# Units of a dilated head's attention begin six matmul blocks apart in place of five

## The chip, the cores and the metric

One core of a Trainium2 chip (trn2) runs the kernel. The metric is the device time of one execution in microseconds; before the change it is 1472.88 us, the median of three runs from 1470.65 to 1472.97. Engines are named as in the profile: PE is TensorE (PEld its weight loads), ACT ScalarE, DVE VectorE, POOL GpSimd, SP the engine that issues the loads.

## What is computed

One decoder layer on 512 tokens of width 2048. The input is multiplied by `w_in`; its columns give queries, keys, values and gates of two branches of attention, and two merge gates.

```python
h = jnp.einsum('bsd,de->bse', x, w_in)
(qa, ka, va, gate_a, qb, kb, vb, gate_b, mg_a, mg_b) = jnp.split(h, IN_OFFSETS, axis=-1)
...
qb = apply_rope(qb.reshape(bn, s_len, n_b, B_HEAD_DIM), positions)
kb = apply_rope(kb.reshape(bn, s_len, n_b, B_HEAD_DIM), positions)
...
    o_g, lse_g = dilated_group(qb[:, :, sl], kb[:, :, sl], vb[:, :, sl], window, dilation)
...
wts = jax.nn.softmax(jnp.stack(lses, axis=0), axis=0)
o_b = jnp.sum(wts[..., None] * jnp.stack(outs, axis=0), axis=0).reshape(bn, s_len, B_OUT_WIDTH)
...
merged = jax.nn.sigmoid(mg_a + b_gate[0]) * y_a + jax.nn.sigmoid(mg_b + b_gate[1]) * y_b
out = layer_norm(DN_ALPHA * x.astype(jnp.float32) + sub.astype(jnp.float32), ln_g, ln_b)
```

Branch A is a sliding window with 16 heads. Branch B, the dilated one, has four output heads of width 128; each joins three patterns (windows 128, 512, 2048 with dilations 1, 4, 16) by one softmax over all their scores.

## The kernel before

**Products.** Every float32 product is made of three: each operand is split in a high part and a rest, and high x high, high x rest and rest x high are accumulated in PSUM (`products`, L955). SP loads weights in jobs of 128 x 1024 into a ring of four slots; ACT copies a job to `w_hi` (`high`, L450), POOL subtracts to get `w_lo` (L425), and PE waits for that.

**Blocks.** PE's work is cut into blocks of six matmuls: one bank of PSUM, one job. A loop over the four heads of branch B (`iter_b`) computes for head h a group of q (three tiles, banks 0 to 2, blocks 0 to 23), one of k and the gate (banks 3, 0, 1, 2; blocks 24 to 55) and one of v (blocks 56 to 87). The last two jobs of a group are taken bank by bank, so that the three tiles of q are complete after the blocks 19, 21 and 23. A complete tile is rotated by its positions (`rope`): ACT writes its swapped halves to `shifted`, of which there is one (L507), and DVE multiplies by cosines (L678) and sines (L679, which also frees the bank) and adds (L682). The rotations of q stand on DVE at the blocks 20, 22 and 24 (`ROPE_PLAN`).

**Attention between the blocks.** While head h is projected, the attention of head h - 1 is worked in, in four units of 128 queries. A table says ahead of which block each stage of a unit stands, and every engine walks through the same table in its own queue (`attend`):

- scores: PE multiplies (L979 to L981), DVE masks and takes the row maximum (L704 to L711), ACT takes the exponential with its sum (L464).
- normalise: DVE takes the reciprocal (L719) and scales `probs_b` by it (L723).
- turn_probs: PE transposes (L1015), ACT and DVE copy the result to `probsT` (L474, L738).
- values: PE multiplies by v (L1036), DVE multiplies by the gate (L761).

`probs_b`, the scores' bank and `probsT` are there once, so a unit's stages wait for those of the unit before. In a block an engine does the table's stages first and what else belongs to the block after them; for a rotation on ACT and the conversion of a job (`high`), the swap comes first. `B_PLAN` at L101 is used for the heads 0, 1 and 2, in the projections of the heads 1, 2 and 3. Head 3's attention runs in the merge that follows, by `B_PLAN_MERGE`.

```python
late = (first if first and u == 0 else usual) + (0,)
plan.setdefault(start + late[k], []).append((name, u))
...
B_PLAN = stages([1 + u * 5 for u in range(B_UNITS)], (3, 4, 7))
```

`usual` holds how many blocks the stages normalise, turn_probs and values stand behind a unit's scores.

Of the kernel before, what the change touches and what calls it, by code (L numbers as in the profile page):

```python
# [55 lines left out]
B_JOBS, B_UNITS = 24, 4  # L56
# [26 lines left out]
def unit_b(h): return h * B_UNITS + A_ITERS * A_UNITS  # L83


def stages(starts, usual, first=None):

    plan = {}
    for k, name in ((0, "normalise"), (2, "values"), (1, "turn_probs"), (3, "scores")):
        for u, start in enumerate(starts):
            late = (first if first and u == 0 else usual) + (0,)
            plan.setdefault(start + late[k], []).append((name, u))
    return plan


A_PLAN = stages([u * 3 for u in range(A_UNITS)], (2, 3, 5), (3, 5, 6))  # L100
B_PLAN = stages([1 + u * 5 for u in range(B_UNITS)], (3, 4, 7))  # L101
B_PLAN_MERGE = stages([u * 3 for u in range(B_UNITS)], (1, 2, 4))


# [32 lines left out]
def build(nc, xT, x, pos, w_in, gate_bias, sinks, w_pa, w_pb, w_out, ln_g, ln_b, rope_rows, mask_a_in, mask_b_in, out):  # L137
    with ExitStack() as ctx:
# [303 lines left out]
        def _(act):  # L442
# [40 lines left out]
            def attend(kind, plan, g, first_unit, i):  # L483
                if kind == "a" and g == 0:
                    q_high(i)
                for stage, u in plan.get(g, ()):
                    if stage == "scores":
                        (exps_a if kind == "a" else exps_b)(u, first_unit + u)
                    if stage == "turn_probs":
                        probs_out(kind, u, first_unit + u)  # L490
# [55 lines left out]
            def iter_b(h, first):  # L546
                for g, (job, group, _, bank, _, last, opens, _) in enumerate(B_BLOCKS):
                    if first:
                        attend("a", A_PLAN, g, unit_a(A_ITERS - 1), A_ITERS - 1)
                    else:  # L550
                        attend("b", B_PLAN, g, unit_b(h - 1), h - 1)
                    if last and group < 2 and bank < 3:
# [71 lines left out]
        def _(dve):  # L624
# [146 lines left out]
            def attend(kind, plan, g, first_unit, i, late=False):  # L771

                if kind == "a" and g == 0:

                    nc.vector.tensor_copy(probs_a[:, :, :, 2 * P + 1:2 * P + 3].rearrange("p j v c -> p (j v) c"),
                                          sink_pair[:, bass.ds(i * 4, 4), :]).then_inc(sink_set, 1)
                    dve.wait_ge(sink_set, i + 1)
                    split_q(1, i * 2)
                if kind == "b" and g == 0:
                    dve.wait_ge(mask_b_in_sem, 16)  # L780
                for stage, u in plan.get(g, ()):
                    a = first_unit + u
                    if stage == "scores":
                        (mask_max_a if kind == "a" else mask_max_b)(u, a)
                    elif stage == "normalise":
                        normalise(kind, u, a)
                    elif stage == "turn_probs":
                        probs_rest(kind, u, a)
                    elif stage == "values":
                        gate_out(kind, u, a, i, late)  # L790
# [48 lines left out]
            def iter_b(h, first):  # L839
                for g, (job, group, _, bank, _, last, opens, _) in enumerate(B_BLOCKS):  # L840
                    if first:
                        attend("a", A_PLAN, g, unit_a(A_ITERS - 1), A_ITERS - 1, late=True)
                    else:
                        attend("b", B_PLAN, g, unit_b(h - 1), h - 1)
                    done_group, tile = ROPE_PLAN_FIRST.get(g, (2, 0)) if first else ROPE_PLAN.get(g, (2, 0))
# [100 lines left out]
        def _(pe):  # L946
# [135 lines left out]
            def iter_b(h, first_iter):  # L1082
                for g, (job, group, q, bank, first, last, opens, released) in enumerate(B_BLOCKS):
                    if first_iter:
                        attend("a", A_PLAN, g, unit_a(A_ITERS - 1), A_ITERS - 1)
                    else:
                        attend("b", B_PLAN, g, unit_b(h - 1), h - 1)
                    if opens:
# [107 lines left out]
```

## Time and profile before

| what | value |
|---|---|
| median of three runs | 1472.88 us |
| the profiled execution: its span (the page lists no other time for it) | 1470.0 us |
| PE, PEld busy | 1413.2 us (96%), 1185.8 us (81%) |
| DVE, ACT, POOL busy | 495.4, 484.6, 656.1 us |
| loads: mean rate | 96 GB/s |

The span runs from the first to the last record of the trace; a run's time is the device's. A busy share of PE counts the modelled length of overlapping matmuls, so that a hole is read from the timeline and the waits, not from the share. The three projections in which `B_PLAN` is used lie at 405 to 784 us of the span; one takes some 126.5 us, and what is shown of one is found in the others at the same distances.

### The profile page before, as it was taken

What the parts mean: (1) busy time and instruction counts of PE and PEld (TensorE: products, weight loads), DVE (VectorE), ACT (ScalarE), POOL (GpSimd) and SP (SyncE); (2) the same over time, 40 slices, a digit from 0 to 9 for tenths busy, and PEclk for the clock granted to TensorE, in tenths of its full rate; (3) what the DMA queues carried; (4) which work ended last, traced back from release to release, by engine and by line L of the source; (5) the groups of instructions that cost most, each with busy time, mean ns of one, the idle gap of its engine ahead of it and who ended that gap; (6) DMA issues with size and microseconds to landing.
All of it is one profiled execution on the core that took longest, in us unless ns stands there. A gap on an engine that the chain in (4) does not pass through costs nothing.

```text
span 1470.0 us, 19999 instructions
## 1 busy us (share of the span) xinstructions
PE 1413.2 (96%) x6692; PEld 1185.8 (81%) x6692; DVE 495.4 (34%) x795; ACT 484.6 (33%) x669; POOL 656.1 (45%) x274
## 2 busy tenths in 40 slices
PE   9979899899999999999999999999999999999994
PEld 7858777778978887897888888888888888888883
DVE  5976676772143226104322111010110101410118
ACT  5254554542333333233333422222222222422121
POOL 4423233343535444353543345454453545554446
PEclk9989999999999999999999999999999999999997
DMA  8322222133323223232333143332332423473322
GB/s 262 93 72 64 62 61 68 53 92 104 88 76 102 64 78 92 84 86 79 97 88 88 57 115 98 91 111 74 101 115 82 114 84 88 140 231 107 93 57 114
DMA packets 191672, 140.60 MB, mean 96 GB/s; under 512 B 17296, under 2 KB 179216, under 8 KB 190736
## 3 DMA queue, kind: packets, MB, share of 16 engines
q1 hardware_dynamic: 191632, 140.08, 32.9%
q8 instruction: 24, 0.39, 0.1%
q14 instruction: 16, 0.13, 0.0%
HBM read 135.82 MB, written 4.19 MB: 95 GB/s over the span
## 4 chain that ended last, share of the span: by engine, by line
PE 77%; DVE 16%; ACT 3%; issue 3%; DMA 1%; SPq 0%; POOL 0%; DVEq 0%; ACTq 0%
PE acc L955 70%; DVE probs_b L723 2%; PE ps_out L1036 1%; ACT shifted L507 1%; DVE shifted L679 1%; DVE k_b L682 1%; PE ps_turn L1010 1%; PE ps_out L1027 1%; PE ps_scores L979 1%; DVE angle L645 1%; DVE rowmax L696 1%; ACT probs_a L458 1%; DVE q_a L682 1%; DVE negmax L698 1%; DVE z L921 1%
## 5 line engine op out<-in xcount | busy, mean ns | idle before, releaser
L425 POOL TENSOR_TENSOR w_lo<-raw,w_hi 128x1024 fp32r<-128x1024 f32 x260 | 632.8, 2441 | 798.8 <-ACT w_hi L450 785.5
L955 PE MATMUL acc<-x_hi,w_hi 128*128 128x512 f32 x1216 | 481.3, 396 | 0.1
L955 PE MATMUL acc<-x_lo,w_hi 128*128 128x512 f32 x1216 | 475.7, 391 | 0.0
L955 PE MATMUL acc<-x_hi,w_lo 128*128 128x512 f32 x1216 | 475.3, 391 | 0.0
L450 ACT ACTIVATE w_hi<-raw 128x1024 fp32r<-128x1024 f32 x256 | 267.5, 1055 | 444.6 <-PE acc L955 424.6
L955 PEld LDWEIGHTS acc<-x_hi,w_lo 128*128 128x128 f32 x1216 | 229.3, 189 | 49.1
L955 PEld LDWEIGHTS acc<-x_hi,w_hi 128*128 128x128 f32 x1216 | 229.6, 189 | 44.7 <-DVE shifted L679 0.5
L955 PEld LDWEIGHTS acc<-x_lo,w_hi 128*128 128x128 f32 x1216 | 229.6, 189 | 43.7
L955 PE MATMUL acc<-w_hi,x_hi 128*128 128x384 f32 (+1 forms) x512 | 186.3, 364 | 5.3 <-DVE shifted L679 4.7
L955 PE MATMUL acc<-w_hi,x_lo 128*128 128x384 f32 (+1 forms) x512 | 185.3, 362 | 0.0
L955 PE MATMUL acc<-w_lo,x_hi 128*128 128x384 f32 (+1 forms) x512 | 185.2, 362 | 0.0
L865 DVE TENSOR_TENSOR part_a<-acc,part_a 128x512 f32<-128x512 f32 x16 | 11.1, 691 | 314.5 <-PE acc L955 314.5
L955 PEld LDWEIGHTS acc<-w_hi,x_hi 128*128 128x128 f32 x512 | 96.1, 188 | 18.7 <-DVE shifted L679 6.0
L955 PEld LDWEIGHTS acc<-w_lo,x_hi 128*128 128x128 f32 x512 | 96.1, 188 | 10.1
L955 PEld LDWEIGHTS acc<-w_hi,x_lo 128*128 128x128 f32 x512 | 96.1, 188 | 9.9
L507 ACT ACTIVATE shifted<-acc 64x512 f32<-64x512 f32 (+1 forms) x76 | 45.0, 592 | 95.5 <-PE acc L955 39.7
L955 PE MATMUL acc<-og_hi,w_hi 128*128 128x512 f32 x192 | 74.7, 389 | 0.0
L955 PE MATMUL acc<-og_lo,w_hi 128*128 128x512 f32 x192 | 74.7, 389 | 0.0
L955 PE MATMUL acc<-og_hi,w_lo 128*128 128x512 f32 x192 | 74.7, 389 | 0.0
L704 DVE TENSOR_TENSOR probs_b<-ps_scores,mask_b 128x512 f32<-128x512 f32 x16 | 11.1, 692 | 163.3 <-PE ps_scores L981 163.3
L458 ACT ACTIVATE probs_a<-probs_a,negmax 128x257 f32<-128x257 f32 (+1 forms) x64 | 30.4, 477 | 78.0 <-DVE negmax L698 78.0
L890 DVE SCALAR_TENSOR_TENSOR z<-z,acc 128x512 f32<-128x512 f32 (+1 forms) x16 | 10.9, 679 | 134.1 <-PE acc L955 134.1
(146 smaller groups left out, 1137.0 us busy)
## 6 DMA issues: line engine op xcount, KB each, us to landing
raw<-w_in SPq DMA_DIRECT2D x384, 128.0 KB, 2.3
raw<-w_in SPq DMA_DIRECT2D x256, 96.0 KB, 2.5
raw<-w_out SPq DMA_DIRECT2D x128, 128.0 KB, 2.9
raw<-w_in SPq DMA_DIRECT2D x64, 192.0 KB, 2.6
raw<-w_pa SPq DMA_DIRECT2D x64, 128.0 KB, 2.3
raw<-xT SPq DMA_DIRECT2D x8, 512.0 KB, 4.7
raw<-w_in SPq DMA_DIRECT2D x64, 64.0 KB, 2.2
raw<-w_pb SPq DMA_DIRECT2D x64, 64.0 KB, 2.5
```

Source lines behind the costliest of these rows:

```text
L425: nc.gpsimd.tensor_tensor(dst, raw[:, slot, :], hi.bitcast(F32), ALU.subtract).then_inc(lo_done, 1)
L450: nc.scalar.activation(w_hi[:, s, :], raw[:, s, :], ACT.Copy).then_inc(hi_done, 1)
L458: e = nc.scalar.activation(s, s, ACT.Exp, bias=negmax[:, j, hh:hh + 1], scale=A_SCALE, accum_out=denom[:, j, hh:hh + 1])
L507: last = nc.scalar.activation(dst[half * k:half * (k + 1), :], src[half * (k ^ 1):half * ((k ^ 1) + 1), :], ACT.Copy)
L645: chain(nc.vector.scalar_tensor_tensor(dst, turns[:], -c * unit, src if k == 0 else dst, ALU.mult, ALU.add))
L679: nc.vector.tensor_tensor(swapped_src, swapped_src, sin[:], ALU.mult).then_inc(src_free, 1)
L682: nc.vector.tensor_tensor(to_order(dst), to_order(dst), from_order(swapped_src), ALU.add).then_inc(rope_done, 1)
L696: nc.vector.tensor_reduce(rowmax[:, j, :], masked, mybir.AxisListType.X, ALU.max).then_inc(rowmax_ready, 1)
L698: nc.vector.scalar_tensor_tensor(negmax[:, j, :], rowmax[:, j, :], -A_SCALE, probs_a[:, j, :, 2 * P + 2], ALU.mult, ALU.min).then_inc(negm ...
L723: last = nc.vector.tensor_scalar(p, p, rdenom[:, j, hh:hh + 1], None, ALU.mult)
L921: nc.vector.scalar_tensor_tensor(z[:, r, c], z[:, r, c], meanvar[:, r, 0:1], g_row[:, c], ALU.subtract, ALU.mult).then_inc(scaled, 1)
L955: ins = nc.tensor.matmul(into[:, 0:cols], s, m, start=start and k == 0, stop=stop and k == n - 1)
```

## The change

The units of a head begin at the blocks 1, 7, 13 and 19, not at 1, 6, 11 and 16, and normalise, turn_probs and values stand 4, 5 and 8 blocks behind the scores, not 3, 4 and 7. Nothing is added or removed.

```diff
-B_PLAN = stages([1 + u * 5 for u in range(B_UNITS)], (3, 4, 7))
+B_PLAN = stages([1 + u * 6 for u in range(B_UNITS)], (4, 5, 8))
```

The blocks ahead of which the stages stand:

| unit | scores | normalise | turn_probs | values |
|---|---|---|---|---|
| 0 | 1, 1 | 4, 5 | 5, 6 | 8, 9 |
| 1 | 6, 7 | 9, 11 | 10, 12 | 13, 15 |
| 2 | 11, 13 | 14, 17 | 15, 18 | 18, 21 |
| 3 | 16, 19 | 19, 23 | 20, 24 | 23, 27 |

(before, now)

VectorE at the end of the group of q, in the order before; acc0 and acc1 are the banks of q's tiles 0 and 1, and L719 and L723 are unit 3's normalisation.

```order
L719 RECIPROCAL rdenom_102<-denom_101 128x1
L723 TENSOR_SCALAR probs_b_63<-probs_b_63,rdenom_102 128x768
L738 COPY probsT_85<-ps_scores 128x256
L848 ISA
L676 ISA
L677 ISA
L678 TENSOR_TENSOR q_b_59<-acc0,cos_b_90 128x512
L679 TENSOR_TENSOR shifted_87<-shifted_87,sin_b_91 128x512
L682 TENSOR_TENSOR q_b_59<-q_b_59,shifted_87 128x512
L677 REGISTER_ALU
L678 TENSOR_TENSOR q_b_59<-acc1,cos_b_90 128x512
```

The same place now:

```order
L678 TENSOR_TENSOR q_b_59<-acc0,cos_b_90 128x512
L679 TENSOR_TENSOR shifted_87<-shifted_87,sin_b_91 128x512
L682 TENSOR_TENSOR q_b_59<-q_b_59,shifted_87 128x512
L761 TENSOR_TENSOR gate_b_64<-ps_out,gate_b_64 128x128
L677 REGISTER_ALU
L678 TENSOR_TENSOR q_b_59<-acc1,cos_b_90 128x512
L679 TENSOR_TENSOR shifted_87<-shifted_87,sin_b_91 128x512
L682 TENSOR_TENSOR q_b_59<-q_b_59,shifted_87 128x512
L719 RECIPROCAL rdenom_102<-denom_101 128x1
L723 TENSOR_SCALAR probs_b_63<-probs_b_63,rdenom_102 128x768
L738 COPY probsT_85<-ps_scores 128x256
```

Unit 3's normalisation stood ahead of both rotations and now stands behind them, with unit 2's gating (L761) between the two.

ScalarE at the same place, as a piece of the difference; L507 are the swaps of q's tiles, L474 is the copy of unit 3's transposes, L450 a conversion to `w_hi`.

```order
 L505 ISA
 L507 ACTIVATE shifted_87<-acc0 64x512 x2
 L449 REGISTER_ALU
 L450 ACTIVATE w_hi_52<-raw_51 128x1024
-L474 ACTIVATE probsT_85<-ps_turn 128x512
 L505 REGISTER_ALU
 L507 ACTIVATE shifted_87<-acc1 64x512 x2
 L505 REGISTER_ALU
 L507 ACTIVATE shifted_87<-acc2 64x512 x2
+L474 ACTIVATE probsT_85<-ps_turn 128x512
 L449 REGISTER_ALU
 L450 ACTIVATE w_hi_52<-raw_51 128x1024 x2
```

The copy of unit 3's transposes moved behind the swaps of the tiles 1 and 2. The exponential of unit 3 (L464) stands right ahead of the first swap now; before, a conversion stood between the two.

## Rows read from the trace of the kernel before

**Rows 1.** Page, part 4: shares of the chain that ended last, by engine.

```profile
PE 77%; DVE 16%; ACT 3%; issue 3%; DMA 1%; SPq 0%; POOL 0%; DVEq 0%; ACTq 0%
```

**Rows 2.** Waits: engine, line, waited for; us in total, times, longest us.

```profile
PEld ps_turn L1015 <- DVE probs_b L723: 7.0, 9, 0.8
```

**Rows 3.** Timeline of PE, units 0 and 1: start us, us, instruction [idle before].

```profile
538.71 0.40 PE L955 MATMUL acc<-x_hi,w_lo 128*128 128x512 f32 x1
538.94 0.60 PE L1015 MATMUL ps_turn<-ident,probs_b 128*128 128x128 f32 x4
...
548.89 0.39 PE L955 MATMUL acc<-x_hi,w_lo 128*128 128x512 f32 x1
549.64 0.66 PE L1015 MATMUL ps_turn<-ident,probs_b 128*128 128x128 f32 x4 [0.36 <-DVE probs_b L723]
```

**Rows 4.** Timelines of DVE and POOL, units 0 and 2.

```profile
537.05 0.16 DVE L719 RECIPROCAL rdenom<-denom 128x1 f32<-128x1 f32 x1 [1.09 <-ACT probs_b L464]
537.25 0.62 DVE L723 TENSOR_SCALAR probs_b<-probs_b,rdenom 128x768 f32<-128x768 f32 x1
...
557.52 2.39 POOL L425 TENSOR_TENSOR w_lo<-raw,w_hi 128x1024 fp32r<-128x1024 f32 x1 [5.68 <-ACT w_hi L450]
...
557.73 2.59 DVE L723 TENSOR_SCALAR probs_b<-probs_b,rdenom 128x768 f32<-128x768 f32 x1
```

**Rows 5.** Chain in order of time, behind unit 3's scores: start us, us, what.

```profile
563.95 2.75 PE acc L955 x12
566.70 1.35 PE ps_out L1036 x12
...
572.00 4.13 PE acc L955 x18
```

**Rows 6.** Timeline of ACT, unit 3's exponential and what follows it.

```profile
566.22 0.94 ACT L464 ACTIVATE probs_b<-probs_b,negmax 128x768 f32<-128x768 f32 x1 [3.39 <-DVE negmax L711]
...
567.16 1.04 ACT L450 ACTIVATE w_hi<-raw 128x1024 fp32r<-128x1024 f32 x1
```

**Rows 7.** Timelines of ACT, POOL and DVE, rotations of q's tiles 0 and 1.

```profile
570.89 1.19 ACT L507 ACTIVATE shifted<-acc 64x512 f32<-64x512 f32 x2 [2.70 <-PE acc L955]
572.12 1.06 ACT L450 ACTIVATE w_hi<-raw 128x1024 fp32r<-128x1024 f32 x1
...
576.50 1.20 ACT L507 ACTIVATE shifted<-acc 64x512 f32<-64x512 f32 x2 [2.84 <-DVE q_b L682]
...
573.25 2.66 POOL L425 TENSOR_TENSOR w_lo<-raw,w_hi 128x1024 fp32r<-128x1024 f32 x1 [2.60 <-ACT w_hi L450]
...
572.38 0.68 DVE L678 TENSOR_TENSOR q_b<-acc,cos_b 128x512 f32<-128x512 f32 x1
...
573.77 2.70 DVE L682 TENSOR_TENSOR q_b<-q_b,shifted 128x512 f32<-128x512 f32 x1
577.73 0.69 DVE L678 TENSOR_TENSOR q_b<-acc,cos_b 128x512 f32<-128x512 f32 x1 [1.26 <-ACT shifted L507]
...
579.73 0.28 DVE L761 TENSOR_TENSOR gate_b<-ps_out,gate_b 128x128 f32<-128x128 f32 x1
```

**Rows 8.** Waits of PE elsewhere in the program.

```profile
PE ps_out L1027 <- DVE probsT_lo L733: 7.8, 4, 2.0
...
PE ps_turn L1010 <- DVE probs_a L723: 3.2, 1, 3.2
```

**Rows 9.** Stretches behind such waits: us, PE busy, PEclk, DMA share, GB/s.

```profile
324.00:328.00 4.00, 4.00 (x14) 0.59 0.00 0
100.00:104.00 4.00, 4.00 (x17) 0.75 0.49 131
160.00:164.00 4.00, 3.02 (x18) 1.00 0.41 110
```

**Rows 10.** Chain in order of time: twelve matmuls in two places.

```profile
117.96 2.77 PE acc L955 x12
...
323.23 4.34 PE acc L955 x12
```

## The prediction

> **What bounds the kernel now.** I read the page's chain of waits first: 77% of it is matmuls, 16% VectorE [rows 1]. TensorE is the path, so the change can only matter where TensorE stands still or runs slower. The list of waits then shows what the attention of the heads 0 to 2 costs it: nine times the transposes of L1015 wait for the normalisation of L723 [rows 2]. Nine is three heads by the units 1, 2 and 3; unit 0 does not wait. The timeline of one head sizes the wait: for unit 0 the transposes start 0.23 us after the last matmul before them, for unit 1 0.75 us after it [rows 3]. So the hole is 0.75 - 0.23 = 0.52 us, and the nine make 4.7 us of the span of 1470.0. VectorE says why: unit 0's scaling took 0.62 us, unit 2's 2.59, as it began 0.21 us after a subtraction of POOL [rows 4]; unit 1 reads alike.
>
> **What goes.** VectorE's queue has the gating of unit u-1 between the row maximum and the normalisation of unit u, and that gating waits for the value product of u-1, which stands two blocks behind the scores of u before and after the change alike. So for units 1 and 2 the normalisation begins where it did, relative to TensorE, and POOL meets it as before; but TensorE comes to the transposes a block later. A block is half of the 2.75 us of [rows 5], 1.37 us, against a hole of 0.52: both holes close, with 0.85 us to spare. Unit 0 only gains slack. The values keep their distance of three blocks behind the transposes, so nothing new waits there. The conversions to w_hi that change places with the exponentials on ScalarE cost nothing: they feed blocks two jobs ahead, and TensorE waits for no POOL subtraction in this stretch (the waits list names none). Taken away, if unit 3's hole is counted with them and its new one priced below: 9 x 0.52 = 4.7 us.
>
> **What comes.** Unit 3 moves past the end of the group that computes q. Its scores go from block 16 to 19, its normalisation from 19 to 23, its transposes from 20 to 24. Blocks 19, 21 and 23 complete q's three tiles, and each is then rotated: ScalarE swaps halves (L507), VectorE runs the three steps of `rope` (L678, L679, L682). The order of the instructions shows the outcome: the rotations of tiles 0 and 1 now stand before unit 3's normalisation on VectorE, where they stood behind it; and on ScalarE the first swap stands behind unit 3's exponential, which is now three blocks later. There is one `shifted` buffer, so swap, rotation, swap, rotation run one after the other. Queued behind them is the normalisation, and behind that TensorE's in-order queue.
>
> I lay this chain out from the end of unit 3's scores, at its old place on the clock, 563.95. TensorE has five blocks and a value product until the transposes: 2.75 + 1.35 + 4.13 = 8.23 us [rows 5]. Those times run from one modelled end to the next, and the following matmul starts 0.16 earlier (538.71 + 0.39 against 538.94, [rows 3]): the transposes would start at 572.02.
>
> The other engines: once VectorE has masked the scores and taken their maximum, ScalarE starts the exponential at 566.22, and it is free again at 567.16 [rows 6]. The swap takes 1.19 us [rows 7]: 568.35. The first rotation has a swap's end before it and, 0.04 later on ScalarE, the conversion of 1.06 us that sends POOL off, as in the trace: there the swap ended at 572.08, the rotation at 576.47, 4.39 us, because L682 sat out POOL's subtraction and took 2.70 [rows 7]. In that case VectorE began at 572.38, 0.3 late, and POOL's record of 2.66 is 0.27 longer than the 2.39 of [rows 4], having waited for L679; without that wait some 4.1. I take 4.2: 572.55. Then 0.03 and a swap of 1.20, 573.78; 0.03 and a rotation that meets no POOL work, since ScalarE's next conversion stands behind unit 3's transposes: 2.00 us from 577.73 to 579.73 [rows 7], 575.81. The reciprocal costs 0.20 and the scaling 0.62 from start to start and end [rows 4], 576.63, and the hand-over some 0.03: 576.66. **The new hole is 576.66 - 572.02 = 4.64 us**, in each of three heads 13.9. Its bounds: with no POOL in the first rotation 2.00 in place of 4.2, a hole of 2.4; with POOL in both, 6.8. I stay at 4.64, since the order swap, conversion, subtraction, L682 is the same one that the row shows.
>
> The Trainium skill, SBUF — State Buffer, section "Who interferes with whom", says that VectorE with two inputs in SBUF and GpSimd share a port pair, and that whichever issues first holds it while the other blocks fully. The trace agrees: 0.62 against 2.59 [rows 4].
>
> What is late after that? The rotation of tile 2 and the banks: TensorE does bank 3 first, then two blocks of banks 0 and 1, whose rotations are done. Bank 2 comes free after VectorE's copy of unit 3's transposes and two steps of the third rotation (such two took 1.39, from 572.38 to 573.77 [rows 7]); TensorE asks for it three blocks and a value product after the transposes, over 5 us. No second hole.
>
> **The clock.** A hole of 4.6 us is longer than most here. The nearest rows: after a wait of 3.2 us the granted clock fell: the mean of 324 to 328 is 0.59, so most of it at 1.2 of 2.4 GHz, and twelve matmuls took 4.34 us for 2.77 [rows 8, 9, 10]: 1.57 us lost. Four waits of up to 2.0 us brought one fall (0.75 from 100 to 104) and three stretches at 1.00, of which one is shown [rows 8, 9]. So zero at one end, 1.57 at the nearest row, and the hole is longer than that row's: I take 1.57 three times, 4.7 us. Should a fall last twice as long, 3.1 each would be the upper end.
>
> **Sum.** -4.7 + 13.9 + 4.7 = +13.9 on the span. The page gives a span of 1470.0 for the profiled execution and no time of its own; the median of the runs, 1472.88, is 2.9 above, which I keep for what lies around the span. 1470.0 + 13.9 + 2.9 = **1486.8 us**, 0.9% slower. A measurement of this kernel can tell about 0.2%, 2.9 us, from no change.
>
> **The rivals.**
> - *The hole comes, the clock stays up.* For it: three of four shorter waits. Against: the 3.2 us wait. With no fall +9.2, 1482.1; with one or two, 1483.7 or 1485.2.
> - *VectorE gets past POOL.* The two race for one gap: L679 ends and L682 is issued some 0.1 us later, while POOL becomes ready at about the end of L679. Were VectorE first, the first rotation would take 2.00, the hole 2.4 a head: 3 x 2.4 - 4.7 = +2.5, 1475.4, or up to 1480 with falls of the clock. By the cited section's rule this is the other outcome: the one that issues first does not wait. Against it: the same pair met in the same order in [rows 7], and POOL won.
> - *Both rotations meet POOL.* A hole of 6.8: +15.7 and the clock's 4.7, 1493.3. Against: no conversion stands between the second swap and unit 3's transposes.
> - *The spare block is enough for unit 3 too (faster).* That is what the edit's two numbers suggest if one counts blocks alone: all nine holes go, -4.7, 1468.2. It decides at 8.07 us from the end of the scores (572.02 - 563.95) for mask, exponential, two swaps, two rotations and the scaling; from the rows they need 12.7, and 10.5 without POOL. For it only that the rotations could start sooner than I place them, though ScalarE's order forbids it.
> - *No change:* a hole of 1.6 us a head would just pay back the 4.7. No row gives that.
>
> That the edit does nothing is excluded by the order of the instructions.
>
> **How the numbers follow.** Forecast with three falls of the clock 0.54; with fewer 0.28; VectorE past POOL 0.07, half of it at the lower end and so within 0.2%; both rotations held 0.04; faster 0.04; even 0.03. Range: from 1479.5, which leaves out the cases without POOL, to 1490, which takes in a clock that stays low somewhat longer; the cases left out are some 0.15 to 0.2. Faster 0.04, same 0.06, slower 0.90.
>
> **What would show it.** In the changed profile the waits of L1015 for L723 should be three of about 4.6 us where there were nine of half a microsecond; the chain of waits in each of the three heads should go scores, L704 to L711, L464, L507, rotation, L507, rotation, L719, L723, L1015; L682 of tile 0 should take about 2.7 us, of tile 1 0.7; the granted clock should be under 1 behind each hole, with twelve matmuls at over 4 us. I am wrong if unit 3's transposes start within a microsecond of the block before them, if units 1 or 2 still wait, or if the head after the hole waits for a bank.

## The result and the profile after

| | median (lowest to highest) | runs |
|---|---|---|
| before | 1472.93 us (1470.65 to 1473.25) | 4 |
| after | 1487.11 us (1486.46 to 1488.32) | 4 |

The medians differ by 14.2 us, a ratio of 1.010 (95% interval 1.0086 to 1.0113): about 1% slower, where 1486.8 us was forecast. The profiled execution took 1486.46 us and has a span of 1484.4 us, 14.4 more than before.

The shares of the chain by engine hardly tell it: TensorE has 77% as before, VectorE 15% for 16% [rows 1]. The page's fourth part, after:

```profile
PE 77%; DVE 15%; ACT 3%; issue 3%; DMA 1%; SPq 0%; POOL 0%; DVEq 0%; ACTq 0%
```

The waits tell it. The waits after (engine, line, waited for; us in total, times, longest):

```profile
PEld ps_turn L1015 <- DVE probs_b L723: 15.0, 3, 5.0
...
PE ps_turn L1015 <- DVE probs_b L723: 13.8, 3, 4.6
```

Nine waits of under a microsecond [rows 2] have become three, one in each head. The timelines of the second head after show who is late. In order they are PE around the hole, ACT's swap and conversion, POOL's subtraction, and VectorE's two sums (start us, us, instruction [idle before]):

```profile
579.09 0.39 PE L955 MATMUL acc<-x_hi,w_lo 128*128 128x512 f32 x1
584.07 1.12 PE L1015 MATMUL ps_turn<-ident,probs_b 128*128 128x128 f32 x4 [4.59 <-DVE probs_b L723]
...
574.62 1.20 ACT L507 ACTIVATE shifted<-acc 64x512 f32<-64x512 f32 x2
575.84 1.06 ACT L450 ACTIVATE w_hi<-raw 128x1024 fp32r<-128x1024 f32 x1
...
576.98 2.41 POOL L425 TENSOR_TENSOR w_lo<-raw,w_hi 128x1024 fp32r<-128x1024 f32 x1 [4.34 <-ACT w_hi L450]
...
577.24 2.70 DVE L682 TENSOR_TENSOR q_b<-q_b,shifted 128x512 f32<-128x512 f32 x1
...
582.60 0.69 DVE L682 TENSOR_TENSOR q_b<-q_b,shifted 128x512 f32<-128x512 f32 x1
```

TensorE's transposes start 4.98 us after the last matmul before them. With the regular 0.23 taken off [rows 3], the hole is 4.75 us. Tile 0's sum L682 takes 2.70 us beside POOL's subtraction, tile 1's 0.69 with no subtraction running: the pattern of [rows 7], now ahead of the normalisation.

The chain in order of time, the second head whole, and the pieces behind the holes of the first and third head:

```profile
451.75 1.11 PE ps_turn L1015 x4
...
453.29 6.19 PE acc L955 x18
459.48 1.34 PE ps_out L1036 x12
...
571.07 0.24 PE ps_scores L981 x2
...
574.62 0.60 ACT shifted L507
...
577.24 2.71 DVE q_b L682
...
580.58 0.60 ACT shifted L507
...
583.29 0.09 DVE rdenom L719
...
583.40 0.63 DVE probs_b L723
...
584.07 1.12 PE ps_turn L1015 x4
585.19 0.43 PE ps_scores L1015 x2
585.62 4.99 PE acc L955 x18
590.61 1.34 PE ps_out L1036 x12
...
715.16 1.12 PE ps_turn L1015 x4
...
716.70 5.92 PE acc L955 x18
722.63 1.34 PE ps_out L1036 x12
```

The chain leaves TensorE with the scores and comes back through swap, rotation, swap, rotation, reciprocal and scaling. Behind the hole, transposes and 18 matmuls take 7.73, 6.54 and 7.47 us to the start of the value product; with TensorE kept busy in the hole the same work takes 5.01 (below). The windows there, after (us, busy of PE, PEld, DVE, ACT and POOL, PEclk, DMA share, GB/s), and two stretches from a part of the program ahead of the edit:

```profile
452.00:456.00 4.00, 4.00 (x13) 3.40 (x13) 2.56 (x4) 2.69 (x4) 1.04 (x1) 0.50 0.00 0
584.00:588.00 4.00, 3.93 (x14) 3.42 (x15) 2.26 (x5) 2.87 (x4) 0.72 (x1) 0.58 0.00 0
716.00:720.00 4.00, 4.00 (x13) 3.23 (x12) 3.15 (x4) 2.49 (x3) 1.64 (x1) 0.50 0.00 0
100.00:104.00 4.00, 4.00 (x25) 3.50 (x24) 2.52 (x7) 1.41 (x6) 1.24 (x1) 1.00 0.40 108
324.00:328.00 4.00, 4.00 (x22) 3.07 (x20) 3.82 (x5) 1.85 (x2) 3.02 (x2) 1.00 0.00 0
```

A PEclk of 0.50 is the lower level, 1.2 GHz: PE is busy throughout, but with 13 or 14 instructions where the same length at 1.00 holds 22 or 25. The last two rows are the stretches that had 0.75 and 0.59 in the execution of before [rows 9].

That matters for comparing spans: nothing that is changed runs ahead of 405 us, and yet the two executions differ there. The first mask of the scores in these projections (L704, timeline by line from 390 to 440 us) gives a mark from which to compare. Before:

```profile
L704 DVE TENSOR_TENSOR probs_b<-ps_scores,mask_b x4: 691/692/692, 407.3 to 437.5; 128x512 f32<-128x512 f32 x4
```

After:

```profile
L704 DVE TENSOR_TENSOR probs_b<-ps_scores,mask_b x4: 690/690/692, 405.9 to 439.0; 128x512 f32<-128x512 f32 x4
```

From the mark to the end it is 1470.0 - 407.3 = 1062.7 us before and 1484.4 - 405.9 = 1078.5 us after: **+15.8 us**. Below, "from the mark" means this difference from the kernel before, for a kernel's profiled execution.

### The profile page after: what moved, and what is told of

The parts are those of the page before. It is cut to its first block, busy times and chain, and to the rows that moved or that the text cites. A ratio compares the mean times of both kernels' runs of the same rounds, so it can differ in the third digit from the quotient of the medians.

```text
span 1484.4 us, 19999 instructions
## 1 busy us (share of the span) xinstructions
PE 1417.5 (95%) x6692; PEld 1190.5 (80%) x6692; DVE 490.2 (33%) x795; ACT 484.5 (33%) x669; POOL 653.6 (44%) x274
## 4 chain that ended last, share of the span: by engine, by line
PE 77%; DVE 15%; ACT 3%; issue 3%; DMA 1%; SPq 0%; POOL 0%; DVEq 0%; ACTq 0%
PE acc L955 71%; ACT shifted L507 1%; DVE shifted L679 1%; PE ps_out L1036 1%; DVE k_b L682 1%; PE ps_turn L1010 1%; PE ps_out L1027 1%; PE ps_scores L979 1%; DVE angle L645 1%; DVE q_b L682 1%; DVE rowmax L696 1%; DMA raw<-xT 1%; DVE z L921 1%; DVE negmax L698 1%; ACT probs_a L458 1%
## 5 line engine op out<-in xcount | busy, mean ns | idle before, releaser
L450 ACT ACTIVATE w_hi<-raw 128x1024 fp32r<-128x1024 f32 x256 | 267.7, 1055 | 455.6 <-PE acc L955 442.5
L507 ACT ACTIVATE shifted<-acc 64x512 f32<-64x512 f32 (+1 forms) x76 | 45.0, 592 | 88.2 <-PE acc L955 31.5
L704 DVE TENSOR_TENSOR probs_b<-ps_scores,mask_b 128x512 f32<-128x512 f32 x16 | 11.1, 691 | 163.2 <-PE ps_scores L981 163.2
```

Of the source, the lines that this page charges most:

```text
L450: nc.scalar.activation(w_hi[:, s, :], raw[:, s, :], ACT.Copy).then_inc(hi_done, 1)
L507: last = nc.scalar.activation(dst[half * k:half * (k + 1), :], src[half * (k ^ 1):half * ((k ^ 1) + 1), :], ACT.Copy)
```

## The experiments

The theory is that unit 3's normalisation stands behind two rotations on VectorE, one of them prolonged by POOL, and that TensorE's clock falls in the hole. The rivals are that something else in the later stages costs the time, that the hole alone does, without the clock, or that only one half of the edit is to blame. The first three kernels below and the one with the values later ran beside a before of 1472.20 us (18 runs), the other four beside one of 1471.89 us (18 runs).

**The rotations moved behind unit 3's normalisation on VectorE**, in the kernel after:

```diff
-ROPE_PLAN = {g + 1: (b[1], b[3]) for g, b in enumerate(B_BLOCKS) if b[5] and b[1] < 2 and b[3] < 3}
+ROPE_PLAN = {(23 + b[3] if b[1] == 0 else g + 1): (b[1], b[3]) for g, b in enumerate(B_BLOCKS) if b[5] and b[1] < 2 and b[3] < 3}
```

> The changed kernel with q's three rotations put behind unit 3's normalisation on VectorE, all else as changed. By my theory (the order on VectorE makes the hole) the 4.6 us wait at unit 3's transposes goes in all three heads, and the rotations, now later, leave up to 1.7 us a head of new waits (bank 1, and the values for their copy behind ScalarE's third swap): 1473, between 1468 and 1476. By the rival that it is the later place of unit 3 itself, beyond the group of q, whatever the order: no change from 1487.

Measured: 1471.65 us (1470.98 to 1473.79), ratio 0.9998 (0.9989 to 1.0007). VectorE in the second head, and the waits of PE from 400 to 830 us:

```profile
570.73 0.62 DVE L723 TENSOR_SCALAR probs_b<-probs_b,rdenom 128x768 f32<-128x768 f32 x1
...
572.65 2.70 DVE L682 TENSOR_TENSOR q_b<-q_b,shifted 128x512 f32<-128x512 f32 x1
```

```profile
PE acc L955 <- DVE shifted L679: 3.9, 6, 1.1
PE ps_out L1036 <- ACT probsT L474: 2.9, 3, 1.0
```

The scaling now takes 0.62 us; the rotation still meets POOL and still takes 2.70, but nobody waits for it at the transposes: no wait at L1015 is left. With the units six apart and all lags of the edit in place, the whole loss is gone. So the order on VectorE makes it, and not the longer lags. Of the 4.7 us to be won, most goes to a new wait of the value product for ScalarE's copy, which now stands behind the third swap (2.9 us in all), and some to short waits for a bank (six, 3.9 us, where the kernel before has three, 3.4 us); from the mark it is -0.2 us.

**TensorE kept busy in the hole**, in the kernel after:

```diff
+                        fill = plan is B_PLAN and u == 3
+                        if fill:
+                            pe.wait_ge(probsT_ready, a)
+                            pe.wait_ge(probsT_rest, a)
+                            for _ in range(14):
+                                nc.tensor.matmul(ps_turn[:], x_hi[:, 0, 0:P], x_hi[:, 0, :], start=True, stop=True)
...
-                        if kind == "b" or u:
+                        if not fill and (kind == "b" or u):
```

> The changed kernel with 14 matmuls of 128x512 (3.2 us) into the idle bank of the transposes, ahead of TensorE's wait for unit 3's normalisation; their result is overwritten. The hole keeps its length, but TensorE works in most of it. If the clock's fall is a cost of its own, some 1.6 us or more a head, it goes: 1482, between 1481 and 1483. If the clock costs nothing beside the hole: 1487. If the matmuls delay the transposes: over 1487.

Measured: 1481.17 us (1479.75 to 1482.48), ratio 1.0065 (1.0050 to 1.0081). PE in the hole of the first head, the chain behind it, and the window there (columns as above):

```profile
447.05 3.33 PE L1006 MATMUL ps_turn<-x_hi 128*128 128x512 f32 x14
```

```profile
451.81 0.66 PE ps_turn L1021 x4
452.47 0.22 PE ps_scores L1021 x2
452.69 4.13 PE acc L955 x18
456.82 1.34 PE ps_out L1042 x12
```

```profile
452.00:456.00 4.00, 4.00 (x22) 3.37 (x22) 3.17 (x4) 2.75 (x4) 1.65 (x1) 1.00 0.00 0
```

The transposes start no sooner (451.81 for 451.75 in the kernel after), yet they and the 18 matmuls take 5.01 us for 7.73, at a granted clock of 1.00. Against this 5.01, the three heads of the kernel after lose 2.7, 1.5 and 2.5 us, **6.7 us for the clock**. The two medians say 5.9, the two ratios, each to its own before, about 5. The clock is traced in one execution of each kernel; its mean over the span, 0.984 to 0.986 in all four executions of the kernel after and 0.989 to 0.990 in the four with the hole filled, speaks for a fall in each. The rest of the slowdown stays, +9.2 us from the mark for +15.8: it is the hole itself.

**POOL's subtraction taken out of the first rotation**: in the kernel after, the conversion that sends POOL off is moved on ScalarE from behind the first swap to behind the third.

```diff
-                    if opens:
+                    if opens and (first or job != 7):
...
+                    if not first and g == 23:
+                        high(job_b(h), 7 + AHEAD)
```

> The changed kernel with ScalarE's conversion of job 9 moved from behind the first swap to behind the third, so that POOL's subtraction does not meet the first rotation. My theory: L682 of tile 0 takes 0.7 in place of 2.7, the hole shrinks by 2.0 to 2.1 us a head to some 2.7: 1481, or down to 1476 where a shorter hole leaves the clock up. Rival that the shared port makes the whole hole: 1468 to 1471. Rival that the port does not matter: 1487.

Measured: 1477.52 us (1476.60 to 1478.90), ratio 1.0039 (1.0026 to 1.0053). Lines behind L568 read two higher here. VectorE's sum of tile 0, the wait, and the chain behind the holes of the first and third head:

```profile
573.77 0.69 DVE L684 TENSOR_TENSOR q_b<-q_b,shifted 128x512 f32<-128x512 f32 x1
```

```profile
PE ps_turn L1017 <- DVE probs_b L725: 7.8, 3, 2.6
```

```profile
450.28 5.71 PE acc L957 x18
...
708.69 4.13 PE acc L957 x18
```

L682's 2.70 us is 0.69 again, and the wait is 2.6 for 4.6: POOL was 2.0 us of each hole. The Trainium skill, SBUF — State Buffer, section "Who interferes with whom", has a VectorE instruction with two inputs in SBUF blocked fully while GpSimd holds their shared port pair. The run agrees: 2.70 us became 0.69 by moving nothing but the conversion that starts POOL. The time came out below the 1481 us expected with the clock's cost unchanged: in the profiled execution it fell behind two of the three shorter holes only (5.71, 5.73 and 4.13 us for 18 matmuls), and each fall cost 1.6 us, where the three in the kernel after cost 2.7, 1.5 and 2.5. By rows, with 0.16 us added to a wait for its hole as in the kernel after (4.75 for 4.59): -4.7 + 3 x 2.75 + 2 x 1.6 = +6.8 us; from the mark +6.4.

**The halves of the edit alone.** Spacing only, in the kernel before:

```diff
-B_PLAN = stages([1 + u * 5 for u in range(B_UNITS)], (3, 4, 7))
+B_PLAN = stages([1 + u * 6 for u in range(B_UNITS)], (3, 4, 7))
```

> Half of the change: units six blocks apart, but normalise, transposes and values at 3, 4 and 7 as before. Unit 3's normalisation then stands between the rotations of tiles 0 and 1 on VectorE. Theory: the holes of units 1 and 2 go, unit 3's is 2.8 us (one rotation and one swap fewer ahead, 3.3 us, and one block less of cover, 1.4): 3 x 2.8 - 4.7 = +3.7, 1476, or up to 1481 with a fall of the clock behind each hole. If the number of blocks of cover decides and not the rotations, it is worse than the change: over 1487.

Measured: 1479.77 us (1477.85 to 1480.57), ratio 1.0054 (1.0037 to 1.0070). The wait and the chain of the second head:

```profile
PE ps_turn L1015 <- DVE probs_b L723: 7.7, 3, 2.6
```

```profile
574.89 2.67 DVE q_b L682
...
578.35 0.66 PE ps_turn L1015 x4
...
579.22 5.72 PE acc L955 x18
```

One rotation, with POOL in it, stands ahead of the normalisation, and the wait is 2.6 us, a hole of 2.75. Units 1 and 2 wait no more, so the spacing alone closes their holes. By rows, with one fall of the clock, it is -4.7 + 3 x 2.75 + 1.6 = +5.2 us, and from the mark +4.7. The medians differ by 7.9: the profiled execution was the fastest of four, and the others took 1.2 to 2.7 us longer. Falls behind the other holes too would give that, but no trace of those executions shows it.

Lags only, in the kernel before:

```diff
-B_PLAN = stages([1 + u * 5 for u in range(B_UNITS)], (3, 4, 7))
+B_PLAN = stages([1 + u * 5 for u in range(B_UNITS)], (4, 5, 8))
```

> The other half: units five blocks apart as before, normalise, transposes and values at 4, 5 and 8. Unit 3's normalisation stays ahead of all rotations, so no large hole. Unit u's transposes and the scores of u+1 now stand ahead of the same block, and the scores wait for VectorE's copy out of the scores' bank: nine waits of some 0.5 us in place of the nine at the transposes, 1472 (1470 to 1475). If the later stages alone were the cost: 1480 or more.

Measured: 1475.35 us (1474.17 to 1477.28), ratio 1.0021 (1.0012 to 1.0031): just above the range expected. PE at the transposes of a unit, which here stand right ahead of the next unit's scores:

```profile
541.75 0.38 PE L1015 MATMUL ps_scores<-ident,probs_b 128*128 128x128 f32 x2
542.74 1.10 PE L979 MATMUL ps_scores<-k_b,q_b 128*128 128x512 f32 x2 [0.61 <-DVE probsT L738]
```

The scores wait until VectorE has copied the last transposes out of their bank. From start to start that is 0.99 us where the next matmul usually follows after 0.13 (452.31 to 452.44 in the kernel that fills the hole); nine times 0.86 is 7.7, less the 4.7 gives +3.0, from the mark +3.3. I had seen this wait coming but put it at some 0.5 us in place of 0.86. In the full edit the wait does not arise, as the transposes stand a block ahead of the next scores.

**The units one block sooner**, in the kernel after:

```diff
-B_PLAN = stages([1 + u * 6 for u in range(B_UNITS)], (4, 5, 8))
+B_PLAN = stages([u * 6 for u in range(B_UNITS)], (4, 5, 8))
```

> The change with every stage one block sooner (units begin at 0, 6, 12, 18). Unit 3's normalisation stands behind one rotation, not two; ScalarE's conversion of job 8 stands between its exponential and the first swap. Theory: a hole of 2.5 to 3.2 us a head, 3 x 2.8 - 4.7 = +3.7, with falls of the clock 1476 to 1482. If one block more or less does not matter: 1487.

Measured: 1477.64 us (1476.49 to 1480.92), ratio 1.0045 (1.0028 to 1.0061). That lies in the range expected. The wait at L1015 is 8.0 us in three (longest 2.7): again one rotation ahead in place of two.

**The nine holes alone.** In the kernel before, VectorE's gating of the previous unit stands between a unit's row maximum and its normalisation. Two kernels change only where the values stand, and with them the gating: one block later, behind the normalisation, or one block sooner.

```diff
-B_PLAN = stages([1 + u * 5 for u in range(B_UNITS)], (3, 4, 7))
+B_PLAN = stages([1 + u * 5 for u in range(B_UNITS)], (3, 4, 8))
```

> The kernel before with one number changed: values eight blocks behind the scores, not seven (units five apart, normalise and transposes at 3 and 4). Unit u's normalisation then stands ahead of the gating of u-1 on VectorE, and starts as soon as the exponential is done, ahead of POOL's subtraction. If the nine holes of the kernel before come from the queue behind the gating, they go and nothing comes: 1468.3, that is 4.7 below the kernel before, with L723 at 0.62 us. If they come from POOL alone, wherever the normalisation stands: 1473.

```diff
-B_PLAN = stages([1 + u * 5 for u in range(B_UNITS)], (3, 4, 7))
+B_PLAN = stages([1 + u * 5 for u in range(B_UNITS)], (3, 4, 6))
```

> The kernel before with values six blocks behind the scores, not seven. The gating of u-1 still stands ahead of u's normalisation on VectorE, but its value product comes a block sooner. If the time at which the gating can run makes the nine holes: they go, 1468.3, like the run with the values a block later. If its place in the queue does: 1472 to 1473.

Measured: 1468.65 us (1465.83 to 1470.08), ratio 0.9973 (0.9961 to 0.9984), and 1468.27 us (1465.06 to 1470.32), ratio 0.9972 (0.9962 to 0.9982). VectorE with the values later, then sooner:

```profile
542.92 0.17 DVE L719 RECIPROCAL rdenom<-denom 128x1 f32<-128x1 f32 x1 [1.10 <-ACT probs_b L464]
543.12 0.62 DVE L723 TENSOR_SCALAR probs_b<-probs_b,rdenom 128x768 f32<-128x768 f32 x1
545.08 0.29 DVE L761 TENSOR_TENSOR gate_b<-ps_out,gate_b 128x128 f32<-128x128 f32 x1 [1.34 <-PE ps_out L1036]
```

```profile
545.19 0.29 DVE L761 TENSOR_TENSOR gate_b<-ps_out,gate_b 128x128 f32<-128x128 f32 x1 [0.54 <-PE ps_out L1036]
545.75 0.16 DVE L719 RECIPROCAL rdenom<-denom 128x1 f32<-128x1 f32 x1 [0.27 <-ACT probs_b L464]
545.95 0.62 DVE L723 TENSOR_SCALAR probs_b<-probs_b,rdenom 128x768 f32<-128x768 f32 x1
```

Either way the normalisation starts when the exponential ends, ahead of POOL's next subtraction (543.91 and 546.75), and takes 0.62 us, where it took 2.59 in [rows 4]; TensorE no longer waits at L1015. The sooner values show that the gating's place in the queue is not what costs: it still stands in between, but its input is there in time. Both beat both kernels, by 0.27% against the one before. From the mark they gain 4.2 and 4.3 us, against 4.7 worked out for the nine holes.

## Why the prediction was right

- **What goes.** Right: units 1 and 2 no longer wait, though unit 2's scaling still meets POOL and takes 2.60 us (564.28, second head after), and the two kernels that touch only the values put the nine holes together at 4.2 to 4.3 us, forecast 4.7.
- **The new hole.** Right in place, order and size: 4.75 us for 4.64. From the end of the scores (571.31) to the end of the first swap (575.82) it took 4.51 us, forecast 568.35 - 563.95 = 4.40, since the swap began 1.06 us after the exponential (573.56 to 574.62) where 0.94 was counted: the read of the exponential's sum on ScalarE (0.19 us), which overlapped the next conversion before, is over when the swap starts. The first rotation took 4.1 from the swap's end to its own (579.95), forecast 4.2.
- **POOL in the first rotation alone.** Right: 2.70 and 0.69 us. The rival with VectorE past POOL did not come about. The price given for it could be measured with the conversion moved: a hole of 2.75, forecast 2.4. One row was set beside the wrong words: the 0.62 against 2.59 that the prediction puts behind the cited rule on two inputs is the scaling's, which reads one array and a 128x1 column; the instruction that reads two arrays is L682, with 0.69 against 2.70.
- **What is late next.** Right: no new wait for a bank followed (three of 3.4 us in all from 400 to 830 us, in the kernel before and after alike).
- **The clock.** Right in kind, mis-sized: "I take 1.57 three times, 4.7 us" should have been 6.7 by the trace, 5 to 5.9 by filling the hole. The price was read from a row behind a shorter wait, in which only matmuls behind the transposes ran at the lower level. Behind these holes the transposes too ran at it (1.12 for 0.66 us), and in the first and third head the clock also came back later. The second head lost 1.5, like the row, and its first twelve matmuls took some 3.6 us (4.99 less six at 0.23), so that the sign "twelve matmuls at over 4 us" held in two heads of three. The upper end given, 3.1 a hole, holds all three. The rival without a fall was put at 1482.1 us; the kernel that keeps TensorE busy measured 1481.17. That a fall comes at all was less settled than the row made it look. Behind the same wait of 3.2 us, which no edit touches, the twelve matmuls took 4.34 or 4.35 us in four of the ten profiled executions (before, rotations moved, lags only, values sooner) and 2.75 to 2.77 us in the other six, the kernel after among them. The forecast took that one of the two outcomes that its trace happened to hold; that it came out right for all three holes is partly luck.
- **The sum.** By the trace -4.7 + 3 x 4.75 + 6.7 = +16.3; from the mark +15.8. On the medians it is +14.2 against the forecast's +13.9. That the forecast stands so close to the profiled execution is partly luck: the clock cost 2.0 us more than its term, but the stretch ahead of the edit was 1.4 us shorter than in the execution of before, and 1486.46 - 1484.4 = 2.1 us lay around the span where 2.9 were kept.

The rival by which the spare block was enough fails as worked out: the work between scores and transposes took 584.03 - 571.31 = 12.72 us (forecast 12.7), where it had 8.07.

## What to carry to other kernels

When a stage is moved by blocks, count what its instructions are moved past in each in-order queue, not only how many blocks of slack they gain: here a gain of one block was paid with two rotations. A short hole on the busiest engine can come from a late input two steps up the queue; moving the work that brings that input (here the values, by one number) closed nine holes that none of the spacings tried here closed without opening others. Where TensorE is the bound, price a new hole with the clock behind it, which here added almost half again (6.7 us on 3 x 4.75).

## What the runs showed of the hardware

The clock was already at its lower level when TensorE resumed after 4.75 us (1.12 us for the transposes), and it stayed there for unequal times: the loss was 2.7, 1.5 and 2.5 us behind three holes of one length. Behind waits of 2.6 to 2.7 us it fell in some heads and not in others of one execution: two of three with the conversion later, one of three with spacing only, two of three with the units one block sooner. There the transposes still took 0.66 us, and a fall cost some 1.6 us. Behind the unchanged wait of 3.2 us it fell in four executions of ten. So the length of such a wait alone did not tell whether the clock fell behind it.

VectorE was held by POOL's subtraction in L682 and L723 (2.70 for 0.69 us, 2.59 for 0.62). It was not held in the mask of the scores, L704, which reads one operand from PSUM: in the kernel before it took 0.69 us at 563.99, inside a subtraction that ran from 562.91 to 565.29.

With the same instructions ahead of the mark, the stretches at 100 and 324 us were at 0.75 and 0.59 in one execution and at 1.00 in another, and the mark came at 405.5 us (conversion later) to 408.6 us (values sooner). Differences of some 3 us between two traces of this kernel may be nothing but this, which is why a mark ahead of the edit served better than the spans.
